# A two-block model kernel: the order of the first modulation sums, first loads and forget sums

**Profiler page.** How to read it: one execution, slowest core, us unless ns; L and a number is a source line. 1 busy time by engine, 2 the same in 40 slices (tenths; PEclk the granted TensorE clock), 3 DMA queues, 4 the chain that set the end, 5 groups by cost and what they waited for, 6 DMA issues and landing times.

```text
span 1421.3 us, 27619 instructions
## 1 busy us (share of the span) xinstructions
PE 1332.2 (94%) x11264; PEld 1270.0 (89%) x11264; DVE 921.7 (65%) x1512; ACT 783.7 (55%) x1448; POOL 504.9 (36%) x525
## 2 busy tenths in 40 slices
PE   0599999999999989999989999999999999999997
PEld 0599988888899889999878899999998899999997
DVE  1888576485446678676686448757678445876755
ACT  1256546455565456455477567646467756754643
POOL 0199999688022025031125121404042502140403
PEclk9999989999999999999999999999999999999999
DMA  9367644433256436665533335655554343555551
GB/s 387 116 204 237 220 152 143 139 108 119 82 171 196 146 99 199 197 188 163 150 89 112 110 94 165 203 172 175 160 171 130 89 133 105 173 182 179 178 152 56
DMA packets 63981, 221.91 MB, mean 156 GB/s; under 512 B 8400, under 2 KB 10480, under 8 KB 62832
## 3 DMA queue, kind: packets, MB, share of 16 engines
q1 hardware_dynamic: 63856, 220.15, 48.9%
HBM read 219.06 MB, written 1.05 MB: 155 GB/s over the span
## 4 chain that ended last, share of the span: by engine, by line
PE 81%; POOL 7%; DVE 7%; DMA 2%; SPq 1%; issue 1%; ACT 1%; DVEq 0%; POOLq 0%; ACTq 0%
PE bank L1397 79%; POOL w_ada_late L2693 3%; POOL arena L2695 2%; DVE arena L2171 2%; PE bank L1400 2%; DVE weights_lo L2163 2%; DMA raw_weights<-in_weights 1%; SPq L1349 1%; SPq L1380 1%; DMA w_ada_late<-in_w_late 0%; DVE residual L2171 0%; ACT arena L1751 0%; POOL arena L2691 0%; DVE residual L2163 0%; DVE arena L2167 0%
## 5 line engine op out<-in xcount | busy, mean ns | idle before, releaser
L2163 DVE TENSOR_TENSOR weights_lo<-raw_weights,weights_hi 128x1024 fp32r<-128x1024 f32 (+1 forms) x367 | 457.4, 1250 | 283.0 <-ACT weights_hi L1757 282.1
L1757 ACT CAST weights_hi<-raw_weights 128x1024 fp32r<-128x1024 f32 (+1 forms) x367 | 378.7, 1033 | 407.9 <-PE bank L1397 383.6
L1397 PE MATMUL bank<-hin_hi,weights_hi 128*128 128x256 f32 (+2 forms) x1576 | 472.5, 300 | 6.3 <-POOL hin_lo L2660 4.4
L1397 PE MATMUL bank<-hin_hi,weights_lo 128*128 128x256 f32 (+2 forms) x1576 | 453.7, 288 | 0.0
L1397 PE MATMUL bank<-hin_lo,weights_hi 128*128 128x256 f32 (+2 forms) x1576 | 452.8, 287 | 0.0
L1397 PE MATMUL bank<-u_hi,weights_hi 128*128 128x272 f32 (+2 forms) x1312 | 382.0, 291 | 9.0 <-POOL u_lo L2660 6.2
L1397 PE MATMUL bank<-u_hi,weights_lo 128*128 128x272 f32 (+2 forms) x1312 | 376.4, 287 | 0.0
L1397 PE MATMUL bank<-u_lo,weights_hi 128*128 128x272 f32 (+2 forms) x1312 | 375.6, 286 | 0.0
L1397 PEld LDWEIGHTS bank<-hin_hi,weights_hi 128*128 128x128 f32 x1576 | 302.9, 192 | 18.3 <-issue 12.1
L1397 PEld LDWEIGHTS bank<-hin_lo,weights_hi 128*128 128x128 f32 x1576 | 302.7, 192 | 2.1 <-issue 1.5
L1397 PEld LDWEIGHTS bank<-hin_hi,weights_lo 128*128 128x128 f32 x1576 | 302.5, 192 | 0.0
(11 more groups left out here) (143 smaller groups left out, 1058.2 us busy)
## 6 DMA issues: line engine op xcount, KB each, us to landing
raw_weights<-in_weights SPq DMA_DIRECT2D x343, 512.0 KB, 3.7
w_ada_late<-in_w_late SPq DMA_DIRECT2D x32, 512.0 KB, 3.8
raw_weights<-in_weights SPq DMA_DIRECT2D x24, 384.0 KB, 3.0
arena<-in_w_early SPq DMA_DIRECT2D x8, 1024.0 KB, 11.9
arena<-in_bias SPq DMA_DIRECT2D x8, 256.0 KB, 2.8
residual<-in_x SPq DMA_DIRECT2D x1, 1024.0 KB, 13.7
out_x<-residual SPq DMA_DIRECT2D x8, 128.0 KB, 2.0
constants<-in_consts SPq DMA_DIRECT2D x1, 952.0 KB, 5.4
```

What stands on the lines that cost most here:

```text
L1397: return e.matmul(dst, left, right, start=start, stop=stop)
L1757: e.copy(unit_hi(i), unit_raw(i)).then_inc(S["split_hi"], 1)
L2163: return e.tensor_tensor(dst, a, b, op)
```

**Old kernel.**

| | before |
|---|---|
| measured, median of 3 | 1422.04 us |
| profiled execution's own time | 1423.05 us |
| its span in the profile | 1421.3 us |
| TensorE (PE) matmul busy | 1332.2 us, 94% |
| VectorE (DVE) busy | 921.7 us, 65% |
| ScalarE (ACT) busy | 783.7 us, 55% |
| GpSimd (POOL) busy | 504.9 us, 36% |
| bytes moved in the first 40th of the span (35.5 us) | 387 GB/s |
| early transfers | 8 of 1024 KB |
| first weight transfers | 512 KB each |
| x, parameters | 1024 KB, 394.5 KB |

**Computes.**

```python
c_act = jax.nn.silu(c)                                   # c: 1 x 1024
mod = (c_act @ w_ada[l] + b_ada[l])[:, None, :]          # w_ada: 1024 x 6144
shift_t, scale_t, gate_t, shift_f, scale_f, gate_f = jnp.split(mod, 6, axis=-1)
h = x * (1.0 + scale_t) + shift_t
proj = h @ w_in[l]                                       # the first weights that are used
...
log_f = jax.nn.log_sigmoid((ff + b_forget[i]).astype(jnp.float32))
c = jnp.cumsum(log_f.astype(jnp.float32), axis=1)        # forgetting attention, 8 heads
logits = q_b @ k.T + c_b[..., None] - c_k[:, :, None, :]
```

**Change tried.** Four things change. (1) The planner lets the early transfers, x and three weight units take the wire in turn (2.5 us for 1 MB, 1.7 us for a unit), and x has to be there before h is made. (2) The first three weight units are issued behind x, between the two halves of the early transfers, and the other units behind all of them. (3) For each group j, TensorE multiplies k tiles 3 and 7 directly by their columns of `c_act` into the bank (`ada_direct`), and VectorE sums the other six. (4) The forget sums of eight heads go to the keys' extra rows by two transfers of four heads, not eight of one; their columns are reordered for it (even heads, then odd).

```diff
+FIRST_UNITS = 3
+FORGET_ORDER = [0, 2, 4, 6, 1, 3, 5, 7]
+FORGET_ROW = [FORGET_ORDER.index(h) for h in range(8)]
...
     def loads(self):
-        for i in range(len(self.units)):
+        for i in range(FIRST_UNITS, len(self.units)):
             if i >= NRAW:
                 yield from self.need(("split_lo", i - NRAW))
-            self.put("load", i)
-            self.lands(("landed", i), 1.7)
+            self.load(i)
+
+    def load(self, i):
+        self.put("load", i)
+        self.lands(("landed", i), 1.7)
...
     def early():
         put("small_load", 0)
+        o.free["wire"] = 3.0
         for e in range(8):
             put("early_load", e)
-            o.ended[("early", e)] = 4.0 + 3.0 * (e + 1)
-            o.at(4.0 + 3.0 * (e + 1), None)
+            o.lands(("early", e), 2.5)
             if e == 3:
                 put("small_load", 1)
+                o.lands(("x",), 2.5)
+                for i in range(FIRST_UNITS):
+                    o.load(i)
         go(o.loads())
         go(o.splits())
         go(small_loads())
         put("eps")
         put("c_act")
         put("table_exp", 0)
+        for j in range(4):
+            go(early_direct(j))
...
+    def early_direct(j):
+        yield from grab(("ada", j))
+        yield from need(("early", 2 * j + 1), ("c_act",))
+        yield from do("ada_direct", j)
+
     def early_cols(j):
-        yield from grab(("ada", j))
+        yield from need(("ada_direct", j))
         yield from do("ada_cols", j)
...
     def h_tile(k):
-        yield from need(("mod", 0 if k < 4 else 2), ("mod", 1 if k < 4 else 3))
+        yield from need(("x",), ("mod", 0 if k < 4 else 2), ("mod", 1 if k < 4 else 3))
...
-                for h in range(FOX_HEADS):
-                    row = EXTRA[h % 2]
-                    e.dma_start(fkx[row:row + 1, h, :], thin[h:h + 1, 4, :]).then_inc(S["fox_c"], 16)
+                for r, row in enumerate(EXTRA):
+                    e.dma_start(by_parity(fkx)[row:row + 1, r, :, :], thin[4 * r:4 * r + 4, 4, :]).then_inc(S["fox_c"], 16)
...
+            def ada_direct(j):
+                b, w = enter("ada", j), early_ap(j)
+                pe.wait_ge(f"early{2 * j}", 16)
+                pe.wait_ge(f"early{2 * j + 1}", 16)
+                pe.wait_ge("c_act", 1)
+                for k in (3, 7):
+                    for m in range(4):
+                        t = mm(b[:, m:m + 1], w[:, k, m * P:(m + 1) * P], cact[:, k:k + 1], k == 3 and m == 0, False)
+                t.then_inc(S["ada_direct"], 1)
+
             def ada_cols(j):
-                b = enter("ada", j)
+                pe.wait_ge("eps", 4)
                 if j < 4:
-                    pe.wait_ge("ada_early", 8 * (j + 1))
+                    b, w = bank("ada", j), early_ap(j)[:, 0, :]
+                    pe.wait_ge("ada_early", 6 * (j + 1))
+                    for m in range(4):
+                        t = mm(b[:, m:m + 1], w[:, m * P:(m + 1) * P], ONE, False, m == 3)
...
             def ada_early(h):
-                w, ks = early_ap(h // 2), range(4 * (h % 2), 4 * (h % 2) + 4)
+                w, first = early_ap(h // 2), 4 * (h % 2)
...
-                for k in ks:
+                for n, k in enumerate(range(first, first + 3)):
...
-                    cq = small[0:w, 104 + 8 * tile + h:105 + 8 * tile + h]
+                    cq = small[0:w, 104 + 8 * tile + FORGET_ROW[h]:105 + 8 * tile + FORGET_ROW[h]]
```

More of the change, by code:

```diff
@@ L142 @@
 ACT gla_decay 1.25 gla_k_keep 0.55 gr_silu 1.15 no_square 0.43 no_rsqrt 1.0 fox_exp 1.3 fox_keep 0.8
-DVE split_lo 1.23 eps 0.3 ada_early 3.0 mod 0.15 h_scale 0.45 x_lo_odd 0.55 hf_scale 0.45 rows_v 1.6 delta_cols 0.25
+DVE split_lo 1.23 eps 0.3 ada_early 2.35 mod 0.15 h_scale 0.45 x_lo_odd 0.55 hf_scale 0.45 rows_v 1.6 delta_cols 0.25
 DVE vb_keep 0.42 conv_a_taps 1.52 band_max 1.15 band_recip 0.17 ob_lo 0.42 half_gate 0.2 weigh_b 0.7 branch_a 0.95
@@ L151 @@
 PE dg_o_norm 0.95 x_sum 0.6 ln_sum 1.0 tokens_turn 0.35 forget_turn 0.3 gla_alpha 0.7 gla_k_turn 0.35 gla_u 0.65 gla_o 1.35
-PE no_sum 0.6 fox_scores 0.95 fox_turn 0.8 fox_out 1.9 unit 0.7
+PE ada_direct 2.0 no_sum 0.6 fox_scores 0.95 fox_turn 0.8 fox_out 1.9 unit 0.7
 """.strip().splitlines():
@@ L158 @@
 HOP = {"PE": 0.22}
-SHARED = {"x_alpha": "c_act", "xr_hi": "x_hi_odd", "fold": "x_lo_odd", "ln_rescale": "x_lo_odd", "meta_rescale": "x_lo_odd", "xr_lo": "x_lo_odd", "rescale": "x_lo_odd", "dg_x_turn": "dg_turned", "spread": "scaled", "forget_turn": "layer_turned", "gla_k_turn": "layer_turned", "dg_kt": "dg_turned", "dg_vt": "dg_turned"}
+SHARED = {"ada_direct": "ada_cols", "x_alpha": "c_act", "xr_hi": "x_hi_odd", "fold": "x_lo_odd", "ln_rescale": "x_lo_odd", "meta_rescale": "x_lo_odd", "xr_lo": "x_lo_odd", "rescale": "x_lo_odd", "dg_x_turn": "dg_turned", "spread": "scaled", "forget_turn": "layer_turned", "gla_k_turn": "layer_turned", "dg_kt": "dg_turned", "dg_vt": "dg_turned"}
 class Plan:
@@ L1366, in bias_load @@
                 if j < NBIAS:
-                    sp.wait_ge("ada_cols", 4)
+                    sp.wait_ge("ada_cols", max(at("ada_cols", n) for n in range(4)))
                 else:
@@ L1427, in unit @@
                     t.then_inc(S["unit"], 1)
+            def ada_direct(j):
[7 more added lines that the diff above has]
+                t.then_inc(S["ada_direct"], 1)
             def ada_cols(j):
-                b = enter("ada", j)
+                pe.wait_ge("eps", 4)
                 if j < 4:
-                    pe.wait_ge("ada_early", 8 * (j + 1))
+                    b, w = bank("ada", j), early_ap(j)[:, 0, :]
+                    pe.wait_ge("ada_early", 6 * (j + 1))
+                    for m in range(4):
+                        t = mm(b[:, m:m + 1], w[:, m * P:(m + 1) * P], ONE, False, m == 3)
                 else:
+                    b, w = enter("ada", j), late_out(j - 4)
                     pe.wait_ge("late_sum", late_count(j - 4, KD - 1))
[L1435 to L1438, removed]
+                    for m in range(2):
+                        t = mm(b[:, m:m + 1], w[:, m * P:(m + 1) * P], ONE)
                 t.then_inc(S["ada_cols"], 1)
@@ L1697, in fox_scores @@
                 pe.wait_ge("fox_zero", 6)
-                pe.wait_ge("fox_c", 16 * FOX_HEADS * (l + 1))
+                pe.wait_ge("fox_c", 16 * 2 * (l + 1))
                 for at_, (a, w), n, tile, mask_at in PIECES:
@@ L1731, in fox_out @@
                 both(0, META, 0, lambda i: fs[0:META, i, 2 * P:2 * P + META], True, True).then_inc(S["fox_out"], 1)
-            here = dict(unit=unit, ada_cols=ada_cols, delta_turn=delta_turn, vb_turn=vb_turn,
+            here = dict(unit=unit, ada_cols=ada_cols, ada_direct=ada_direct, delta_turn=delta_turn, vb_turn=vb_turn,
                         band_scores=band_scores, band_turn=band_turn, band_out=band_out, dg_norm=dg_norm, dg_gb=dg_gb, dg_kk=dg_kk,
@@ L2189, in ada_early @@
                     else:
-                        dve.wait_ge("ada_early", 8 * (h // 2) + k)
+                        dve.wait_ge("ada_early", 3 * h + n)
                         stt(w[:, 0, :], w[:, k, :], cact[:, k:k + 1], w[:, 0, :], ALU.mult, ALU.add).then_inc(S["ada_early"], 1)
@@ L2791 @@
         thin[:, (1 + l) * P:(1 + l) * P + GLA_LOW] = w2[:, 1536:1536 + GLA_LOW]
-        thin[:, (1 + l) * P + 32:(1 + l) * P + 40] = w2[:, 3088:3096]
+        thin[:, (1 + l) * P + 32:(1 + l) * P + 40] = w2[:, [3088 + h for h in FORGET_ORDER]]
     sources = {"w_thin": thin, "w_in": w_in, "w_branch_a": v["w_branch_a"][0], "w_branch_b": v["w_branch_b"][0], "w_o": v["w_o"][0],
@@ L2815 @@
         "params": np.concatenate([columns(prm[name]) for name, _ in _PRM], axis=1), "consts": constants(),
-        "params8": np.ascontiguousarray(np.stack([v["a_log"][0], v["dt_bias"][0], v["b_forget_2"][0], v["b_forget_2"][1]], axis=1)),
+        "params8": np.ascontiguousarray(np.stack([v["a_log"][0], v["dt_bias"][0], *(v["b_forget_2"][l][FORGET_ORDER] for l in range(LAYERS))], axis=1)),
         "bias": bias,
```

**Estimate beforehand.** The prediction took TensorE, busy 94% of the span, to lack mostly time at the start, which transfers would bound after the change. 1422 - 25 (start) - 2 (forget transfers) is 1395, plus 1 for moved waits: 1396 us, range 1389 to 1406.

**After the run.** The changed kernel takes 1384.65 us (median of 4 runs, 1384.29 to 1385.88). The kernel before took 1421.93 us beside it (4 runs, 1417.03 to 1422.76).

What follows compares the result with a forecast made beforehand.

Steps and rivals of the forecast that it cites:

- the 30.6 us: Start of the kernel: when the weight lands for which VectorE's first job, a weight remainder, sits 28.2 us.
- this wait: Start: VectorE sits 28.2 us for a weight remainder before the modulation sums; removing it takes 25 us off the path.
- nearly all of it would reach the end: After the start: TensorE, GpSimd's late sums and the weights behind move along, so nearly the whole 25 us shift arrives.
- the transfers would bound it: Start: early transfers set its length, 30 to 32 us; TensorE's last column sums end at 34.5 to 37, not 61.7.
- VectorE's eight saved steps: Start: VectorE loses eight sum steps (6 us), worth nothing once transfers bound it.
- The products of these units: Start, TensorE: 36 first-half matmuls of three units, about 12 us, fit between 20 and 35 us.
- The forget sums: Forget layers: two transfers save at most the 3.6 us that TensorE waits for them; 2 us counted.
- the end of the sum: Whole kernel: 1422 - 25 - 2 is 1395, plus 1 us for moved waits, giving 1396 us.
- moved waits: Whole kernel: the planner lays out everything anew, so 1 us is added for waits that it moves.

**Why the prediction was right about the start and wrong about the sum.**

**The main cause.** VectorE's program had weight remainders, for weights that land behind 8 MB of early transfers, in front of the modulation sums. VectorE waited 28.2 us for the first of them, while the sums' data landed. The last of these data were there at 26.8 us, but the sums ended at 60.55. (The first weight landed at 28.1 us; the 30.6 us that the prediction reads off are the third's.) Letting the planner reckon the early transfers on the wire puts the sums first. With that step alone the kernel took 1399.23 us, 19.9 us less than the kernel before beside it, and its first stage (up to a reciprocal that is looked up in both traces) came 23.8 us earlier. The whole change brings that stage forward by 24.2 us, of 37 us measured. The prediction named this wait, gave it 25 us and said that nearly all of it would reach the end. For the changed kernel that was right: the lead is 31.6 us at the end of the delta rule and 38.4 at the end, and never goes back to 24.

**What bounds the start.** The prediction held that the transfers would bound it: the last early one at 30 to 32 us, the last column sums on TensorE at 34.5 to 37. They came at 30.8 and 37.1 us (61.7 before). The times were right, the bound only in part. VectorE of the changed kernel waits for no transfer from 20 to 40 us and takes up the last three sums 2.1 us after their data (start, us, what):

```profile
32.90 2.33 DVE L2201 SCALAR_TENSOR_TENSOR arena<-arena,parameters 128x512 f32<-128x512 f32 x3
```

So VectorE's eight saved steps, which the prediction held to be worth nothing, were worth something: with all eight k tiles on VectorE again, in a plan of its own, the start came 3.8 us later. But that much was lost before. Three weight units in front put off the last early transfer by 3.9 us, from 26.9 us without them, and with neither units in front nor direct products the start was only 0.4 us later. By difference the units cost some 3.4 us; no run has the direct products without them. The products of these units did fit into the time before the second half of the modulated input h, as forecast, but that gained nothing. TensorE ran out of them, its clock fell at 32 us, and it took up the second half at 1.2 GHz until 43 us, while the kernel without them stayed at the full clock. By 44 us each had done 62 matmuls of the weight units.

**The forget sums.** The prediction counted 2 us for sending them by two transfers instead of eight, and set 3.6 us, TensorE's wait, as the most that could come. They gave 4.3 us between the two profiled executions, all in the second layer, and 5.6 us when eight transfers were put back into the changed kernel. The wait of the first layer (1.1 us) bought nothing. What was mis-sized is the second layer: a wait of TensorE of 2.6 to 3.0 us was followed by the lower clock, which cost 1.7 us in the kernel before and 3.4 us with the eight transfers put back. The kernel before around that wait (length, busy time and count of TensorE, its weight loads, VectorE, ScalarE and GpSimd, then the granted clock, the share of the transfers and GB/s):

```profile
1082.00:1084.00 2.00, 0.06 (x1) 0.09 (x1) 1.84 (x6) 1.94 (x5) 0.00 (x0) 0.96 0.03 2
1084.00:1088.00 4.00, 4.00 (x15) 2.98 (x16) 2.02 (x7) 0.30 (x1) 0.00 (x0) 0.59 0.01 2
```

The changed kernel has neither there: TensorE is busy throughout at a clock of 1.00.

**The term that was missing.** The step that failed most is the end of the sum, where the rest of the kernel was to move along with the start, at a cost of 1 us for moved waits. The granted clock had no term there. Between the two profiled executions the rest gave 10 us instead: 7.4 in the delta rule and the band attention and 2.6 around the layer norm behind them. TensorE's idle time is the same 6.4 us in the first of these stretches, and 6.8 of the 7.4 us are granted clock: 11.9 us went to the lower clock before, 5.1 after. The second stretch is plainer still, since there every engine has the same program in both kernels. The kernel before loses 1.7 us to the lower clock twice there, the changed kernel nothing. Here is the first place: the kernel before waits for a normalisation and then runs at 0.57 of the clock for 4 us:

```profile
490.00:493.00 3.00, 1.01 (x4) 0.64 (x5) 2.21 (x5) 1.48 (x4) 0.00 (x0) 1.00 0.41 164
493.00:497.00 4.00, 4.00 (x20) 3.72 (x19) 3.61 (x9) 4.00 (x10) 0.00 (x0) 0.57 0.02 4
```

The changed kernel waits there as long and keeps its clock:

```profile
458.00:461.00 3.00, 0.70 (x2) 0.30 (x2) 2.21 (x5) 1.10 (x3) 0.00 (x0) 1.00 0.49 171
461.00:465.00 4.00, 3.93 (x27) 3.77 (x27) 3.70 (x9) 4.00 (x10) 0.00 (x0) 1.00 0.00 0
```

So one and the same wait can be followed by the lower clock or not. The Trainium skill ("TensorE: Matmul & The Clock Gate", section "What's actually happening") says that the windows in which the chip looks at TensorE are free-running and do not begin anew with a kernel. The pair above agrees with it and does not prove it: equal work and equal waits, 32 us apart, 0.57 and 1.00.

**How much of the 10 us belongs to the change.** Not all. With the new order, three profiled executions (as it is, with eight forget transfers, and held by 29.7 us at its start) lost 5.1, 5.1 and 6.8 us in the delta rule and the band attention. With the order of before, two (as it is and held by 11.0 us) lost 11.9 and 8.5. The two ranges do not overlap. But a new order as such does not spare the clock: the kernel with only the planner's account changed has another order there and lost 13.7 us, the one without direct products lost 6.8. The 2.6 us behind can't come from the order, which is the same there.

The two profiled executions also lie at opposite ends of what was measured. The mean granted clock was 0.980 in that of the kernel before and 0.986 in that of the changed kernel. In 21 other executions of the kernel before it was 0.980 to 0.986 with a median of 0.984, in the four of the changed kernel 0.983 to 0.986 with a median of 0.9835. Over whole executions, then, the changed kernel's clock is no better, and the 6.8 us can't be taken for what the change gives. All 25 runs of the kernel before have a median of 1419.08 us (1415.32 to 1424.14), and the profiled one took 1423.05. Against that median the change is worth 34 us. Beyond the start and the forget sums some 6 us remain (34 - 24 - 4), 5 if the forget sums gave 5.6. What part of them is the order and what the place of the waits in time stays open.

**What to carry to other kernels.**

When an engine runs a fixed program, look for its first wait that ends later than the data of the work behind it: here three remainders in front of the sums put the start off by 24 us, and a planner that forgets 8 MB on the wire had put them there. When TensorE is busy for nearly all of the span, count its waits with the lower clock behind them, and give the forecast a range for it; the kernel before moved by 9 us between runs, and stretches of 1.7 us at a time came and went. Work that was pulled forward on TensorE gained nothing here, because the next work came too late for it: with it TensorE did 55 matmuls from 25 to 32 us and 50 at a granted clock of 0.57 until 44 us, without it 8 and 73 at the full clock, and both stood equal. Transfers that are put in front for such work push back the ones behind them, here by 3.9 us.

**What the runs showed of the hardware that was not expected.**

- The lower clock comes in stretches that cost 1.7 us or a multiple (1.71, 3.41, 5.12 and 6.83 us, each summed as 1 - clock over slices of 1 us), also where TensorE's records show no idle time: in the kernel before it fell at 182 us for 10 us, and matmuls had been recorded throughout the 10 us in front of it, though only four a microsecond from 176 to 179 us.
- Issuing a forget transfer takes the DMA queue about as long for four rows as for one: a median of 0.61 us for the 4 issues of the changed kernel, 0.59 us for the 16 of before. Two transfers for eight therefore took some 3.5 us (8 x 0.59 - 2 x 0.61) off the queue in each layer.
- VectorE's blocks of 1024 columns took 0.91 us each and began 1.07 us apart, so 26 of them took 27.8 us, where their durations add up to 23.7. The start came 29.7 us later.
